# A diagonal state space computed in blocks of 8 tokens instead of token by token

### Which function is being tuned?

```python
def _s5_mixer(u, lam_re, lam_im, log_step, b_re, b_im, c_re, c_im, d_skip, w_glu, b_glu):
    # u: 1 x 512 x 512, in 32 groups of 16 channels, each group with 64 complex states
    step = exp(log_step)[:, None]
    mag = exp(lam_re * step)
    ar, ai = mag * cos(lam_im * step), mag * sin(lam_im * step)
    ...
    bu_r = einsum('blgc,gpc->blgp', uf, bbr)
    bu_i = einsum('blgc,gpc->blgp', uf, bbi)
    # x[l] = a * x[l - 1] + bu[l], complex, along the 512 tokens
    _, _, xr, xi = lax.associative_scan(_complex_affine_combine, (a_r, a_i, bu_r, bu_i), axis=1)
    y = einsum('blgp,gcp->blgc', xr, c_re) - einsum('blgp,gcp->blgc', xi, c_im) + d_skip * uf
    y = gelu(y.reshape(bsz, seq, SSM_WIDTH), approximate=False)
    return y * sigmoid(y @ w_glu + b_glu)
```

### What does the change do?

A block of 8 tokens becomes one column. The input u is written in an order in which the 64 tokens with the same place in their block lie together, is stored to memory and read back with 8 tokens times 16 channels on the partitions. A product with an input map (64 states, 8 tokens, 16 channels) gives each block's contribution to the state; rotation and scan then run over 64 blocks instead of 512 tokens, with 8 pairs of groups side by side in one instruction. The outputs are the sum of a triangular (Toeplitz) product inside the block and of a product of the state before the block with an output map; they come out with blocks on the partitions and are turned back by 64 small products with the identity. GpSimd makes both maps in the projection stage, and in the attention stage the turns of 64 blocks; there TensorE also makes the triangular kernel in one job and turns the input map in eight others, in place of the filler products, and ScalarE copies each result out. The diff, cut to its core; of the old bodies, which stand above, only the new side is shown:

```diff
                     last.then_inc(scored, 1)
                     if beside:
                         beside.pe(pe, j)
-                    for _ in range(WARM if warm is not None else 0):
-                        nc.tensor.matmul(banks[7][:, 0:P], warm, warm, start=True, stop=True)
+                    if not (aside and aside.pe_aside(pe, j, banks[7], ident)):
+                        if aside:
+                            pe.wait_ge(aside.kept, sum(at < j for at in aside.STEPS))
+                        for _ in range(WARM if warm is not None else 0):
+                            nc.tensor.matmul(banks[7][:, 0:P], warm, warm, start=True, stop=True)
                 if 0 <= j - 2 < len(jobs):
                     turn(j - 2)
                 h, part = divmod(j - MIXED_FROM, TT)
...
             for j in range(len(jobs) + MIXED_FROM + TT + 1):
                 if j < len(jobs):
+                    if aside:
+                        aside.act_aside(act, j, banks[7])
                     h, q = jobs[j]
                     w = keys(q) * P
                     act.wait_ge(maxed, j + 1)
...
                         nc.vector.memset(halves[64 * k:64 * k + 64, 64 - 64 * k:128 - 64 * k], 0.0)
+                def by_block(x):
+                    return x.rearrange("p (k s) -> p k s", s=BLOCK)
+                u_steps = [("dve", True, lambda f, ps, s: nc.vector.tensor_tensor(uT[:, f, :].rearrange("p (s k) -> p k s", s=BLOCK), by_block(ps),
+                                                                                  by_block(rstd), ALU.mult))]
                 qk = Linear("mix_qk", dram["w_in"], 0, 8, DC, x, scaled_to(qkT, rstd), fed=fold)
...
     NAMES = "c_loaded step_done angles_ready exps_done sines_done dve_step bias_loaded pool_step squared inverse"
...
             v.tensor_tensor(lre, cols("lam_re"), step, ALU.mult).then_inc(self.angles, 1)
             sine(nc, link, th, turns, self.turns_int[:], sn, cs).then_inc(self.angles, 1)
-        if i == 13:
+        if i == 7:
             dve.wait_ge(self.squared, 1)
             v.reciprocal(den, den).then_inc(self.inverse, 1)
+    def times(self, link, g, out, tmp, x, y, minus):
+        (xr, xi), (yr, yi) = x, y
+        link(g.tensor_tensor(out, xr, yr, ALU.mult))
+        link(g.tensor_tensor(tmp, xi, yi, ALU.mult))
+        link(g.tensor_tensor(out, out, tmp, ALU.subtract if minus else ALU.add))
...
         link(g.tensor_tensor(tmp, cols("lam_im"), cols("lam_im"), ALU.mult))
         g.tensor_tensor(den, den, tmp, ALU.add).then_inc(self.squared, 1)
         pool.wait_ge(self.squared, 1)
+        def power_of(n, k=1):
+            return tuple(decay[:, which, n:n + k, :] for which in range(2))
+        link(g.memset(decay[:, 0, 0, :], 1.0))
+        link(g.memset(decay[:, 1, 0, :], 0.0))
+        link(g.tensor_tensor(decay[:, 0, 1, :], mag, cs, ALU.mult))
+        link(g.tensor_tensor(decay[:, 1, 1, :], mag, sn, ALU.mult))
+        n = 1
+        while n < BLOCK:
+            (ar, ai), (br, bi) = power_of(1, n), (x.to_broadcast([P, n, N]) for x in power_of(n))
+            (cr, ci), t = power_of(n + 1, n), self.big[:, 0:n * N].rearrange("p (n i) -> p n i", i=N)
+            self.times(link, g, cr, t, (ar, ai), (br, bi), True)
+            self.times(link, g, ci, t, (ar, ai), (bi, br), False)
+            n *= 2
+        link(g.tensor_scalar(zr_, decay[:, 0, 1, :], -1.0, None, ALU.add))
+        aim = decay[:, 1, 1, :]
         link(g.tensor_tensor(fr, zr_, cols("lam_re"), ALU.mult))
         link(g.tensor_tensor(tmp, aim, cols("lam_im"), ALU.mult))
         link(g.tensor_tensor(fr, fr, tmp, ALU.add))
...
         pool.wait_ge(self.inverse, 1)
         link(g.tensor_tensor(fr, fr, den, ALU.mult))
         link(g.tensor_tensor(fi, fi, den, ALU.mult))
+        link(g.tensor_tensor(den, mag, mag, ALU.mult))
+        link(g.tensor_tensor(den, den, den, ALU.mult))
+        link(g.tensor_tensor(den, den, den, ALU.mult))
+        pool.wait_ge(self.loaded, 48)
+        def room(k, n):
+            return self.big[:, k * N * C:(k + n) * N * C]
+        c_re, c_minus, t = (room(k, 1).rearrange("p (i c) -> p i c", c=C) for k in range(3))
+        fr, fi = bc(fr, C), bc(fi, C)
+        self.times(link, g, c_re, t, (self.c_re, self.c_im), (fr, fi), True)
+        self.times(link, g, c_minus, t, (self.c_re, self.c_im), (fi, fr), False)
+        link(g.tensor_scalar(c_minus, c_minus, -1.0, None, ALU.mult))
+        def over_steps(x, n):
+            return x.unsqueeze(2).to_broadcast([P, N, n, C])
+        def over_channels(which, steps):
+            return decay[:, which, steps, :].rearrange("p n i -> p i n").unsqueeze(3).to_broadcast([P, N, len(range(OUT_STEPS)[steps]), C])
+        steps = slice(0, OUT_STEPS)
+        ar, ai = over_channels(0, steps), over_channels(1, steps)
+        cr, cm = over_steps(c_re, OUT_STEPS), over_steps(c_minus, OUT_STEPS)
+        t = self.in_turned.rearrange("p two i s c -> p (two i s c)")[:, 0:N * OUT_STEPS * C].rearrange("p (i n c) -> p i n c", i=N, n=OUT_STEPS)
+        self.times(link, g, self.out_map[:, 0], t, (cr, cm), (ar, ai), False)
+        self.times(link, g, self.out_map[:, 1], t, (cm, cr), (ar, ai), True)
+        power_k = lambda k: (power[:, k, 0, :], power[:, k, 1, :])
+        link(g.tensor_scalar(power[:, 0, 0, :], cs, 1.0, None, ALU.mult))
+        link(g.tensor_scalar(power[:, 0, 1, :], sn, 1.0, None, ALU.mult))
+        for k in range(8):
+            (c_, s_), (c2_, s2_) = power_k(k), power_k(k + 1)
+            link(g.tensor_tensor(tmp, s_, s_, ALU.mult))
+            link(g.tensor_tensor(c2_, c_, c_, ALU.mult))
+            link(g.tensor_tensor(c2_, c2_, tmp, ALU.subtract))
+            link(g.tensor_tensor(s2_, s_, c_, ALU.mult))
+            link(g.tensor_scalar(s2_, s2_, 2.0, None, ALU.mult))
+        steps = slice(0, BLOCK)
+        ar, ai = over_channels(0, steps), over_channels(1, steps)
+        br, bi = over_steps(self.b_re, BLOCK), over_steps(self.b_im, BLOCK)
+        t = self.big[:, 0:N * BLOCK * C].rearrange("p (i n c) -> p i n c", i=N, n=BLOCK)
+        self.times(link, g, self.in_turned[:, 0], t, (br, bi), (ar, ai), True)
+        self.times(link, g, self.in_turned[:, 1], t, (br, bi), (ai, ar), False)
         pool.wait_ge(self.bias_loaded, 16)
         g.memset(self.bias[0:64, :, 448:512], NEG)
...
+    def take_aside(self, sems):
+        (self.inputs_stored, self.inputs_loaded, self.turned, self.kept, self.kernel_made, self.kernel_stored, self.kernel_loaded,
+         self.cleared, self.table_step) = sems
+    def sp_aside(self, sp):
+        sp.dma_start(self.dram["ssm_u"].rearrange("(f p) n -> p f n", p=P), self.uT[:]).then_inc(self.inputs_stored, 16)
+        sp.wait_ge(self.inputs_stored, 16)
+        u = self.dram["ssm_u"].rearrange("(g c) (s k) -> s c g k", c=SSM_GROUP, s=BLOCK)
+        for m in range(BLOCK):
+            sp.dma_start(self.inputs[m * SSM_GROUP:(m + 1) * SSM_GROUP], u[BLOCK - 1 - m]).then_inc(self.inputs_loaded, 16)
+        sp.wait_ge(self.kernel_made, 1)
+        sp.dma_start(self.dram["ssm_k"].rearrange("(a q) n -> q a n", a=4), self.kernel[:]).then_inc(self.kernel_stored, 16)
+        sp.wait_ge(self.kernel_stored, 16)
+        sp.wait_ge(self.cleared, 1)
+        k = self.dram["ssm_k"].rearrange("(g c) n -> c g n", c=SSM_GROUP)
+        for m in range(BLOCK):
+            sp.dma_start(self.toeplitz[m * SSM_GROUP:(m + 1) * SSM_GROUP, :, (BLOCK - 1 - m) * SSM_GROUP:],
+                         k[:, :, 0:(m + 1) * SSM_GROUP]).then_inc(self.kernel_loaded, 16)
+        sp.wait_ge(self.inputs_loaded, 16 * BLOCK)
+        sp.wait_ge(self.kernel_loaded, 16 * BLOCK)
+    def pe_aside(self, pe, j, bank, ident):
+        if j not in self.STEPS:
+            return False
+        s = self.STEPS[j]
+        if s:
+            pe.wait_ge(self.kept, s)
+            for k in range(4):
+                which, i = divmod(4 * (s - 1) + k, SSM_TILES)
+                last = self.nc.tensor.transpose(bank[:, k * P:(k + 1) * P], self.in_turned[:, which, i].rearrange("p s c -> p (s c)"), ident)
+        else:
+            for i in range(SSM_TILES):
+                a, q = divmod(i, 4)
+                for which in range(2):
+                    last = self.nc.tensor.matmul(bank[32 * q:32 * q + 32, a * P:(a + 1) * P], self.b_pad[:, which, i, :],
+                                                 self.out_map[:, which, i, 0:BLOCK, :].rearrange("p n c -> p (n c)"),
+                                                 start=(which == 0), stop=(which == 1), skip_group_check=True)
+        last.then_inc(self.turned, 1)
+        return True
+    def act_aside(self, act, j, bank):
+        if j - 1 not in self.STEPS:
+            return
+        s = self.STEPS[j - 1]
+        act.wait_ge(self.turned, s + 1)
+        if s:
+            which, i = divmod(4 * (s - 1), SSM_TILES)
+            self.nc.scalar.copy(self.in_map[:, which, i:i + 4, :].rearrange("p i n -> p (i n)"), bank).then_inc(self.kept, 1)
+        else:
```

(168 more changed lines are left out.)

125 lines of the change are left out of this document (26 added, 99 removed).

### Where does the old version spend its time?

The page is one execution under the profiler, slowest core; times in us unless marked ns, Lnnn a source line. Parts: engine busy times, 40 slices in busy tenths (PEclk is TensorE's granted clock), DMA queues, the critical chain, the costliest instruction groups (busy, mean ns, idle before and its releaser), DMA issues. The chain is left out here.

```text
span 4680.9 us, 60713 instructions
## 1 busy us (share of the span) xinstructions
PE 4475.7 (96%) x23048; PEld 3809.7 (81%) x23048; DVE 3124.4 (67%) x5382; ACT 1710.8 (37%) x2853; POOL 968.1 (21%) x934
## 2 busy tenths in 40 slices
PE   9889899999999999998999999999988999999999
PEld 7428689899999999887877778888877777878887
DVE  6576756899978888777555665533766665665443
ACT  4404433334333333433333343422423434353332
POOL 4661004664632333013000011000022010020000
PEclk9899999999999999999999999999999999999999
DMA  3003124798989999410222213333201221213332
GB/s 118 28 30 97 50 91 162 248 306 276 307 289 357 336 335 338 159 45 19 86 70 65 78 50 113 92 98 97 93 5 50 86 77 46 90 50 113 95 97 79
DMA packets 236465, 610.74 MB, mean 130 GB/s; under 512 B 23312, under 2 KB 108560, under 8 KB 235024
## 3 DMA queue, kind: packets, MB, share of 16 engines
q1 hardware_dynamic: 199312, 472.62, 31.4%
q0 software_dynamic: 36864, 134.23, 8.0%
HBM read 557.22 MB, written 49.55 MB: 130 GB/s over the span
## 5 line engine op out<-in xcount | busy, mean ns | idle before, releaser
L553 DVE TENSOR_TENSOR weight_low<-ring,weight_high 128x1024 fp32r<-128x1024 f32 (+2 forms) x648 | 760.1, 1173 | 942.5 <-PE banks L106 891.1
L541 ACT CAST weight_high<-ring 128x1024 fp32r<-128x1024 f32 (+2 forms) x728 | 730.1, 1005 | 542.6 <-PE banks L106 531.6
L104 PE MATMUL banks<-x_high,weight_high 128*128 128x512 f32 x1856 | 758.5, 409 | 31.0 <-DVE weight_low L553 17.9
L105 PE MATMUL banks<-x_low,weight_high 128*128 128x512 f32 x1856 | 727.6, 392 | 0.0
L106 PE MATMUL banks<-x_high,weight_low 128*128 128x512 f32 x1856 | 727.4, 392 | 0.0
L104 PEld LDWEIGHTS banks<-x_high,weight_high 128*128 128x128 f32 x1856 | 351.3, 189 | 124.3 <-issue 26.7
L553 POOL TENSOR_TENSOR weight_low<-ring,weight_high 128x1024 fp32r<-128x1024 f32 (+1 forms) x22 | 50.4, 2295 | 1929.8 <-PE banks L106 1842.9
L105 PEld LDWEIGHTS banks<-x_low,weight_high 128*128 128x128 f32 x1856 | 351.1, 189 | 82.1 <-issue 10.5
L106 PEld LDWEIGHTS banks<-x_high,weight_low 128*128 128x128 f32 x1856 | 351.0, 189 | 74.7
L104 PE MATMUL banks<-xn_high,weight_high 128*128 128x384 f32 x1024 | 352.9, 345 | 17.9 <-POOL weight_low L562 17.2
L105 PE MATMUL banks<-xn_low,weight_high 128*128 128x384 f32 x1024 | 342.6, 335 | 0.0
(11 more groups left out here) (679 smaller groups left out, 9687.4 us busy)
## 6 DMA issues: line engine op xcount, KB each, us to landing
ring<-in_peer_u SPq DMA_DIRECT2D x128, 512.0 KB, 4.6
ring<-in_peer_v SPq DMA_DIRECT2D x128, 512.0 KB, 5.3
ring<-in_w_up SPq DMA_DIRECT2D x64, 512.0 KB, 3.6
ring<-in_w_down SPq DMA_DIRECT2D x64, 512.0 KB, 3.5
ring<-in_w_gate SPq DMA_DIRECT2D x48, 512.0 KB, 3.6
acts<-dot_act SPq DMA_DIRECT2D x124, 192.0 KB, 4.1
activations<-acts SPq DMA_DIRECT2D x124, 192.0 KB, 5.5
ring<-in_w_gdn_in SPq DMA_DIRECT2D x34, 512.0 KB, 3.5
```

Source lines behind the costliest of these rows:

```text
L104: nc.tensor.matmul(out, w_high, x_high, start=start, stop=False)
L105: nc.tensor.matmul(out, w_high, x_low, start=False, stop=False)
L541: self.nc.scalar.copy(self.wH[:, g % HIGHS, 0:kc * P], self.ring[:, g % SLOTS, 0:kc * P]).then_inc(self.high_made, 1)
L553: ops.tensor_tensor(self.wL[:, g % LOWS, 0:kc * P], self.ring[:, g % SLOTS, 0:kc * P], self.wH[:, g % HIGHS, 0:kc * P].bitcast(F32), ALU.s ...
```

### How fast was the old version?

| | |
|---|---|
| time, median of 3 runs | 4678.23 us (4676.36 to 4685.52) |
| profiled execution: span | 4680.9 us |
| busy in the span: TensorE, VectorE, ScalarE, GpSimd | 96%, 67%, 37%, 21% |
| projection stage, last matmuls (18 filler products) | 107.63 us, for 2.17 us |
| projection stage, last GpSimd instruction | ends at 111.02 us |
| values turned: 16 transposes of 128 columns | 111.35 us, for 1.94 us |
| band attention: ScalarE's first and last instruction | 114.34 us to 214.86 us |
| state-space stage: ScalarE's first and last instruction | 215.13 us to 332.99 us |
| gated unit, ScalarE's first instruction | 333.26 us |

### What was expected?

Three stages follow one another behind barriers, DVE's passes filling the state-space stage and GpSimd ending the projection stage. State space -72, projection +27 and attention +3 give -42 us: 4637 us, 8 times in 10 between 4613 and 4665.

### Faster or slower?

Change in run time: -1.0%.

The changed kernel takes 4630.83 us (median of 4 runs, 4630.02 to 4632.11) against 4677.3 us for the kernel before, measured beside it: 46.5 us less, a ratio of 0.9896 with a 95% interval of 0.9883 to 0.9908. The forecast was 4637.

A forecast was written before the change was run, and what follows sets the result against it.

The forecast's parts named there:

- saving of 72 us: State-space stage: six DVE products, two scans and four GpSimd products run twice instead of sixteen times; 72 us saved.
- The size of the stage: New state-space stage after the change: estimated at 46 us, against 215.1 to 333.0 us on the old timeline.
- the second part: End of the state-space stage: output products, copies, transposes and Gelu take 20 us, half of it already started.
- The products into the state: Start of the new state-space stage: TensorE's products into the state take 4 us.
- The projection stage: GpSimd's larger table work ends this stage near 138 us, 27 us later, with nothing to hide behind.
- The reciprocal that it waits for: Projection stage: GpSimd's awaited reciprocal comes six of 16 weight tiles earlier, at about 62 us.
- The small products behind it: Projection stage, GpSimd after the reciprocal: small products take 5 us.
- the output map: Projection stage, GpSimd: making this table takes 26 us.
- The powers and the input map: Projection stage, GpSimd: powers take 16 us, then the input map 24 us.
- The attention: Loses GpSimd's longest work and ScalarE's 32 copies, gains nine steps where TensorE waits for ScalarE: +3 us.
- The sum: Whole kernel: state-space, projection and attention changes, -72 + 27 + 3 = -42 us.
- The rival that lost: GpSimd twice as long on two-axis broadcasts, projection 77 us later, state stage 55 us: about 4695 us; slower 0.08.

### Why was the prediction right, and where its sum was off?

**The main cause.** The state-space stage fell from 118.1 to 31.8 us, because the block form takes work from three engines at once, and the old loop was held by more than one of them. VectorE set the pace there, at 6.42 us a pass for six products and two scans over 512 columns: with VectorE's work kept and most of TensorE's and all of GpSimd's left out of 14 of the 16 passes, a pass still took 6.42 us and the kernel gained 3.1 us. But TensorE needed 5.46 us a pass for its own six products: with VectorE's work left out of 14 passes the kernel gained only 13.7 us, and with GpSimd's left out too only 19.9 us. GpSimd's four products come to 5.1 us a pass (an estimate, 4 times 1.27 us), so they would probably have been the next limit; that was not run. In the changed kernel VectorE is busy for 16 us of the stage, TensorE for 22 and GpSimd for 11, where in 96 us of the old loop they were busy for 93, 84 and 74.

The forecast counted the passes of VectorE and GpSimd and got the direction and most of the size from them. It put some 220 small TensorE products into the new stage, but did not price the 96 products of 512 columns that they replace, and so did not see that the gain hangs on them too. From its counts of VectorE and GpSimd the same saving of 72 us would have followed for a change that leaves TensorE's work as it is; the run closest to that, with VectorE's and GpSimd's work left out of 14 of the 16 passes and TensorE's whole, gained 19.9 us.

**The size of the stage, a term mis-sized.** The forecast put the new stage at 46 us. The parts that it named, 24 us until VectorE and GpSimd are done and 20 us for output products, copies, transposes and Gelu, add up to 44, and it took nothing off for the half of the second part that it expected to have started by then. Measured were 20.5 us from the first product to the last shifted state, and 10.9 from there to the last Gelu. The products into the state were priced right (4 us, measured 3.95). The second part was over-priced: the output products of the first half began 6.4 us before the last shifted state, and each of the two turnings back of 32 small products took only 2.08 us. The term was -72 us and measured -86.4.

**The projection stage, the mechanism right and the term mis-sized.** The forecast said that GpSimd, which ended that stage before, would end it 27 us later, near 138 us, with nothing to hide behind. Its own terms (a start at 62 us, then 5 + 26 + 16 + 24) add up to 133, so 5 us of the 27 have no term. GpSimd ended the stage 36.9 us later, at 147.9. The reciprocal that it waits for came 5.5 us later than assumed: VectorE reaches it only behind a normalisation's reciprocal of 3.34 us and product of 0.75. The small products behind it took 9.2 us instead of 5, and the output map 30.7 us instead of 26, of which some 3 us (an estimate) are GpSimd held up by VectorE. The powers and the input map came out within 1.1 us of the forecast. With all twelve long instructions on GpSimd replaced by fills, GpSimd ended at 100.7 us, TensorE ended the stage at 111.6, and the kernel took 4588.65 us: the maps' arithmetic on GpSimd costs 42.2 us, 36 of them in the projection stage. The rest is about 1.5 us in each of the three stages behind it; for the turning of the values the lower clock after TensorE's idle 24.7 us shows it (granted 0.50, and 3.65 us instead of 1.94), for the other two the cause was not separated.

**A cost that the forecast lacked.** The long instructions on GpSimd held up VectorE's weight work and so TensorE, which ended the projection stage 13.8 us later than before. As GpSimd ended later still, TensorE's lateness cost nothing by itself; what counted was the other direction, the 3 us by which VectorE held up GpSimd. In a kernel whose GpSimd list were shorter in total but as long in each instruction, TensorE's lateness would probably count as well; that was not tried.

**The attention, a step with the wrong sign.** The forecast expected +3 us for the band attention, for steps in which TensorE waits for ScalarE's copy out of the bank that the new side work shares with the filler products. Those waits came; TensorE's waits of the stage after (us in total, times, longest) show:

```profile
PE banks L1065 <- ACT ssm_late_room L1550: 6.3, 8, 1.3
```

But the stage got 4.9 us shorter in the two profiles, and some 3 us shorter against the other three executions of the same old attention code (98.2 to 98.7 us). The doubling of the table of turns that was dropped seems to have cost more: ScalarE, which also carries the softmax, waited for GpSimd once for 4.8 us, and did 32 scaled copies. Its waits in the stage before:

```profile
ACT turns L1477 <- POOL turns L1462: 4.8, 1, 4.8
```

The two heads in which most of that fell took 33.4 us there (144.41 to 177.85 us), at a granted clock of 0.80. Two heads with the new side work take 23.6 us (186.08 to 209.64 us), at 1.00. That this dropped work is the whole of the difference was not tested by a run of its own.

**The sum.** Forecast -72 + 27 + 3 = -42 us. Measured by stages -86.4 + 36.9 + 1.6 - 4.9 = -52.8 us in the two profiled executions and -46.5 us between the medians. That the total came so close is partly luck: a new state-space stage priced too high and a list on GpSimd priced too low partly cancelled.

**The rival that lost.** The strongest way to end slower that the forecast named was that operands broadcast along two axes cost GpSimd twice as much. They cost nothing extra: a product took 3.84 us for 2048 elements, against 1.90 us for 1024 with a plain broadcast before the change.

### What carries over to other kernels?

Before a loop's busiest engine is relieved, price the next two: here VectorE at 6.42 us a pass stood just ahead of TensorE at 5.46, and the form that cut both made the stage almost fourfold faster, where relieving VectorE alone gained 13.7 us. Work that a faster form needs once, such as tables, lands somewhere; if it lands on the engine that already ends its stage, it lengthens the stage, here by 36.9 us, though that engine was busy for only a fifth of the whole span. Such tables might be spread over a stage where the engine is idle (in the attention stage of the changed kernel GpSimd idled from 181.9 to 209.9 us); that was not tried here, and a part that is needed early cannot wait.

### What did the runs show of the hardware?

VectorE's sum of two operands in SBUF waited for GpSimd's running instruction as a whole: 5.33 to 6.13 us instead of 1.22, always 1.08 or 1.09 us after the end of GpSimd's instruction. In the same stretch VectorE's reciprocals, with one operand, kept their 3.34 us, and its products from PSUM with one operand in SBUF their 0.68 us. The Trainium skill, SBUF — State Buffer, section "SBUF: two separate sides", says that a VectorE instruction with two inputs in SBUF and a GpSimd instruction that reads SBUF share a port pair under "an exclusive lock, not a bandwidth split" that the one which starts first holds for the whole instruction; this trace agrees, by the 1.08 us. With GpSimd filling memory instead, the same sum took 1.22 us beside the fill. While such a pair meets, a GpSimd instruction's length is what the VectorE instruction may have to wait, and the other way round: GpSimd's sum of 2304 elements took 6.03 us where it had started beside a held-up VectorE sum, and about 5.05 would be expected from 4.49 us for 2048 (an estimate).

A sum of two tensors of 2048 fp32 elements took GpSimd 4.49 us here. The Trainium skill, GPSIMD Engine Reference, section "Elementwise — side-by-side cycle accounting", states 4497 ns for it, and the trace agrees.
